# Two modulation vectors formed on TensorE instead of VectorE, and the tables of angles made before them

## The chip, the cores and the metric

The kernel runs on one core of one Trainium2 chip. The metric is the device time of one execution in microseconds (us), lower is better. All weights lie in HBM; activations stay in SBUF.

## The reference

Two layers. In each, four times over, a modulation vector set is made from one conditioning vector `c` and a weight of 1024 x 3072:

```
def adaln(c, w, b):
    m = jax.nn.silu(c) @ w + b
    shift, scale, gate = jnp.split(m, 3, axis=-1)
def modulate(x, shift, scale):
    return x * (1.0 + scale[:, None, :]) + shift[:, None, :]
...
    h = modulate(x, shift, scale)
    y = ab_mixer(h, ...)            # layer 0; layer 1: retention_mixer
    x = layer_norm(ALPHA * x + (1.0 + gate) * y, g, b)
    ... the same again around hier_moe(h, ...)
```

`x` is 256 tokens by 1024. The mixer of layer 0 projects `h` by `w_in` (short convolution and latent attention with rotary angles, whose cos and sin come from `positions`); layer 1 is a retention mixer with rotary angles of its own. Each layer ends in a mixture of 32 experts. Everything is computed in fp32.

## The kernel before, in words

The kernel is one program written by hand for five engines, each with its own list of instructions; semaphores order them. TensorE, VectorE, ScalarE, GpSimd and SyncE appear as PE, DVE, ACT, POOL and SP in the profile.

The twelve vectors (shift, scale and gate for each of four sublayers) are called thirds. Third m is `silu(c)` times a weight piece of 1024 x 1024, which is loaded as eight blocks of 128 x 1024 (512 KB), numbered n = 8m to 8m+7; `ada_buf(n)` is the block's place in the SBUF arenas `M` and `W`. In `ada_sum(n)` VectorE multiplies block n by its column of `c_silu` and adds it into an accumulator (L1453 for the first block of a third, L1457 for the others). After eight of them TensorE sums the accumulator over partitions by a product with ones (`third` on PE, L962). VectorE then picks the vector out of PSUM (`third` on DVE, L1467 and L1472), and adds the bias (L1476, L1479) into `mod_c`. Third 7 alone is made another way, by `third_direct`: TensorE multiplies each block by `c_rep`, which holds `silu(c)` repeated over 32 columns, four 32-column products for a block, which write four partition groups (L978).

SyncE issues the large loads in one order: `c`, blocks 0 to 3, the table of constants `cst`, `x`, blocks 4 to 15, then the first mixer's weights (`w_low` at L595, convolution and up-projection weights), blocks 16 to 23, and so on. From block 8 on, a block's load waits until the buffer it goes to has been read, by a count in `ada_used` (L518). Blocks 20 and later have four buffers among them, so block 20 waits for VectorE's sum of block 16.

ScalarE issues 21 small loads (positions, gains, biases, norm vectors, the gate biases; L789 to L797) on its own DMA queue, and all of them count into one semaphore, `small_ld`. TensorE waits for the full count before it transposes the gain rows (L1149) and the positions (L1151) to columns; VectorE waits for it before it casts the positions (L1720).

The start then runs so. VectorE sums blocks 0 to 15, casts the positions, finishes thirds 0 and 1, and makes the even banks of `hT` (the modulated, transposed `x`; `h_banks(0)`, L1498) while ScalarE makes the odd ones (L734). TensorE then starts the low-rank projection (L1157), and beside it VectorE makes the tables of angles (L1736 to L1746), whose sines ScalarE takes (L803, L804). After that come convolution products (L1165), the turned low-rank rows (L1180, L1768), and VectorE's sums of blocks 16 to 23.

Of the kernel before, what the change touches and what calls it, by code (L numbers as in the profile page):

```python
# [20 lines left out]
ACT = mybir.ActivationFunctionType  # L21
# [7 lines left out]
P = 128  # L29
# [3 lines left out]
KD = D // P  # L33
# [26 lines left out]
DIRECT = LATE - KD  # L60
# [100 lines left out]
def build(nc, a, out):  # L161
    ctx = ExitStack()
    with ctx:
# [7 lines left out]
        W = sb("W", [P, 24576])  # L171
# [56 lines left out]

        def sums(n):

            return n - KD if n > DIRECT else n

        def ada_loaded(n):

# [162 lines left out]
        probT = M[:, 5704:6472].rearrange("p (b c) -> p b c", b=2)  # L397
        soft = M[:, 6472:6600]
        low_sq = M[:, 6600:6856]
        c_rep = M[:, 256:512].rearrange("p (k r) -> p k r", k=KD)  # L400


# [110 lines left out]
        def _(sp):  # L513
            def load_ada(n):

                ring = 8 if n < FIRST + RING else RING if n < LATE else 2
                if n >= 8 and n not in (DIRECT, DIRECT + 5, DIRECT + 6, DIRECT + 7, LATE, LATE + 1):
                    sp.wait_ge(ada_used, sums(n - ring + 1))  # L518
                s, u, k = n // KD // 3, n // KD % 3, n % KD
                ld, _ = ada_loaded(n)  # L520
                sp.dma_start(ada_buf(n), rows8(ada_w[s])[:, k, D * u:D * (u + 1)]).then_inc(ld, 16)
# [197 lines left out]
        def _(act):  # L719
# [8 lines left out]
            def h_banks(s):  # L728

                for bank in (1, 3):  # L730
                    act.wait_ge(xT_ps, 4 * s + bank + 1)
                    act.wait_ge(third_ready, 3 * s + 2)
                    for k in (2 * bank, 2 * bank + 1):
                        ins = act.activation(hT[:, k, :], PS[:, bank, 256 * (k % 2):256 * (k % 2) + 256], ACT.Identity,  # L734
                                             bias=mod_c[:, s, 0, k:k + 1], scale=mod_c[:, s, 1, k:k + 1])
                    ins.then_inc(hT_odd, 1)
# [42 lines left out]

            act.wait_ge(c_ld, 16)  # L780
            act.activation(c_silu[:, :], c_in[:, :], ACT.Silu).then_inc(c_silu_ready, 1)
            for dst, src in (
                (pos_i, a["positions"][0].rearrange("(t p) -> t p", p=P)),
                (gain_rows[0:16, :], a["ret_gn_g"][0].rearrange("(k p) -> k p", p=P)),
                (gain_rows[16:18, :], a["ab_q_norm_g"][0].rearrange("(k p) -> k p", p=P)),
                (gain_rows[18:19, :], a["ab_kv_norm_g"][0].rearrange("(k p) -> k p", p=P)),
                (gain_rows[19:31, :], a["ab_conv_w"][0].rearrange("j (c p) -> (j c) p", p=P)),
            ):
                act.dma_start(dst, src).then_inc(small_ld, 16)  # L789
# [7 lines left out]
                act.dma_start(gates[0:1, s, :], ada_b[s][2 * D:3 * D].unsqueeze(0)).then_inc(small_ld, 16)  # L797


            h_banks(0)  # L800

            act.wait_ge(angle_ready, 4)
            act.activation(trig_m[:, :, :, :], trig_m[:, :, :, :], ACT.Sin)  # L803
            act.activation(trig_r[:, :, :, :], trig_r[:, :, :, :], ACT.Sin).then_inc(trig_ready, 1)  # L804

            for t in range(TT):
                act.wait_ge(lowrank_sb, t + 1)
# [147 lines left out]
        def _(pe):  # L955
# [11 lines left out]
                        ins = pe.matmul(PS[:, bank + h, :], ones, acc[:, cut], start=True, stop=True)  # L967
                ins.then_inc(third_ps, 1)

            def third_direct(batch):  # L970

                if batch == 0:
                    pe.wait_ge(c_silu_ready, 2)
                pe.wait_ge(*ada_loaded(DIRECT + 4 * batch))
                for k in range(4 * batch, 4 * batch + 4):
                    block = ada_buf(DIRECT + k)
                    for j in range(4):
                        ins = pe.matmul(PS[32 * j:32 * (j + 1), 7, 0:256], c_rep[:, k, :], block[:, 256 * j:256 * (j + 1)],  # L978
                                        start=(k == 0), stop=(k == KD - 1))
                if batch:  # L980
                    ins.then_inc(third_ps, 1)

            def turn_x(s):

# [10 lines left out]
            def h_ready(s):  # L995
                pe.wait_ge(hT_even, 2 * (s + 1))
                pe.wait_ge(hT_odd, 2 * (s + 1))

            def router(l):

                s, n = 2 * l + 1, GROUPS + EXPERTS
                if l:
                    pe.wait_ge(third_ready, 11)
                pe.wait_ge(rw_ld, 64 * (l + 1))
                for k in range(KD):
                    if k % 2 == 0:
                        pe.wait_ge(hT_odd if k // 2 % 2 else hT_even, 2 * s + k // 4 + 1)
                    ins = pe.matmul(PS[0:n, LOGIT, 0:SEQ], router_w[:, k, :], hT[:, k, :], start=(k == 0), stop=(k == KD - 1))
                ins.then_inc(logitT_ps, 1)
                pe.wait_ge(logitT_sb, l + 1)  # L1010
                for t in range(TT):
                    ins = pe.transpose(PS[:, LOGIT + 1, 64 * t:64 * t + n], logitT[:, P * t:P * (t + 1)], ident[0:n, 0:n])
                ins.then_inc(logit_ps, 1)
                if l == 0:
                    third(6, 6)
                    third_direct(1)
                else:
                    third(11, 6)
                pe.wait_ge(mask_ready, l + 1)
                pe.matmul(PS[:, RANK, 0:32], upper, mask[:, 0, :], start=True, stop=True)  # L1020
                pe.matmul(PS[:, RANK, 32:64], ones, mask[:, 0, :], start=True, stop=False)
                pe.matmul(PS[:, RANK, 32:64], upper, mask[:, 1, :], start=False, stop=True).then_inc(rank_ps, 1)
                pe.matmul(PS[:, TOTAL, 0:32], ones, mask[:, 0, :], start=True, stop=False)
                pe.matmul(PS[:, TOTAL, 0:32], ones, mask[:, 1, :], start=False, stop=True).then_inc(total_ps, 1)
# [115 lines left out]
                            pe.wait_ge(d["added"], 4 * e + 2 * t + 2)  # L1140


            pe.wait_ge(in_ld, 32)
            turn_x(0)
            third(0, 4)
            third(1, 5)

            pe.wait_ge(small_ld, 16 * SMALL_LOADS)
            pe.transpose(PS[:, 7, 0:31], gain_rows, ident[0:31, 0:31])  # L1149
            pe.wait_ge(pos_rows, 1)  # L1150
            pe.transpose(PS[:, 7, 32:34], pos_r, ident[0:TT, 0:TT]).then_inc(columns_ps, 1)  # L1151
            h_ready(0)
            pe.wait_ge(lowrank_ld, 16)

# [118 lines left out]
                    third(5, 4)  # L1273


            third_direct(0)
            turn_x(1)
            router(0)
            experts(0)
# [157 lines left out]
        def _(dve):  # L1437
# [274 lines left out]
                    normal(s, t)  # L1712

            dve.wait_ge(c_silu_ready, 1)
            for n in range(2 * KD):
                ada_sum(n)


            dve.wait_ge(small_ld, 16 * SMALL_LOADS)
            dve.tensor_copy(pos_r, pos_i).then_inc(pos_rows, 1)  # L1720
            third(0, 4)
            third(1, 5)
            h_banks(0)
            dve.wait_ge(columns_ps, 1)
            ch.step(dve.tensor_copy(gains[:, :], PS[:, 7, 0:31]))
            dve.tensor_copy(pos_f[:, :], PS[:, 7, 32:34]).then_inc(columns_sb, 1)
# [4 lines left out]
            for trig, at, half, tmp in ((trig_m, C_INVM, ROPE // 2, M[:, 0:32]), (trig_r, C_INVR, DK // 2, M[:, 0:128])):  # L1731
                n = tmp.shape[1]
                flat = [trig[:, u].rearrange("p t c -> p (t c)") for u in range(2)]
                ang, turns = M[:, 128:128 + n], M[:, 256:256 + n]
                for t in range(TT):
                    ch.step(dve.tensor_scalar(ang[:, half * t:half * (t + 1)], cst[:, at:at + half], pos_f[:, t:t + 1], None, ALU.mult))  # L1736
                ch.hold()
                for u, quarter in ((0, 0.25), (1, 0.0)):
                    ch.link(dve.tensor_scalar(turns, ang, float(1 / TWO_PI), quarter, ALU.mult, ALU.add))
                    ch.link(dve.tensor_scalar(turns, turns, ROUND, None, ALU.add))  # L1740
                    ch.link(dve.tensor_scalar(turns, turns, -ROUND, None, ALU.add))
                    ch.link(dve.scalar_tensor_tensor(tmp, turns, -PI_A, ang, ALU.mult, ALU.add))
                    ch.link(dve.scalar_tensor_tensor(tmp, turns, -PI_B, tmp, ALU.mult, ALU.add))
                    ch.link(dve.scalar_tensor_tensor(tmp, turns, -PI_C, tmp, ALU.mult, ALU.add))
                    ch.link(dve.tensor_scalar(tmp, tmp, float(quarter * TWO_PI), SIN_MAX, ALU.add, ALU.min))
                    dve.tensor_scalar(flat[u], tmp, -SIN_MAX, None, ALU.max).then_inc(angle_ready, 1)  # L1746
                    tables += 1
                    dve.wait_ge(angle_ready, tables)
            for t in range(TT):
                dve.wait_ge(lowrank_ps, t + 1)  # L1750
                dve.tensor_copy(low[:, t, :], PS[:, t, 0:LOWRANK]).then_inc(lowrank_sb, 1)
# [231 lines left out]
        def _(pool):  # L1983
# [32 lines left out]
            for i, n in enumerate(SHARED):  # L2016
                acc = ada_acc(n // KD)
                pool.wait_ge(ada_scaled, i + 1)
                pool.wait_ge(ada_used, n)
                pool.tensor_tensor(acc, acc, ada_buf(n), ALU.add).then_inc(ada_used, 1)  # L2020
            x_with_gain(0)
            x_with_gain(1)
# [25 lines left out]
```

## Time and profile before

| | |
|---|---|
| median of three runs | 891.9 us (891.2 to 896.87) |
| the profiled execution | 892.67 us |
| its span, first to last instruction | 890.9 us |
| TensorE busy | 745.3 us, 84% |
| VectorE busy | 402.7 us, 45% |
| ScalarE busy | 207.2 us, 23% |
| DMA | 307.72 MB, mean 345 GB/s |
| chain that ended last | TensorE 47%, DMA 29%, VectorE 10%, GpSimd 6% |

The span is the time between the first and the last instruction; the profiled execution's own time is 1.77 us longer, for what lies around it. The chain that ended last is followed back from the last instruction through what released each one; an engine that is busy but not on it costs nothing there. Two of the DMA queues matter here: q1 carries the loads that SyncE issues, q10 the small ones that ScalarE issues.

### The profile page before, as it was taken

Reading aid. Unit: us, or ns where it says so; the run is one execution under the profiler, and the core shown is the slowest. Engines: PE = TensorE matmul, PEld = TensorE weight load, DVE = VectorE, ACT = ScalarE, POOL = GpSimd, SP = SyncE. Lnnn points to the kernel's source line nnn. Section 1 sums busy time; section 2 is a strip of 40 time slices with the busy share of each in tenths; the row PEclk is TensorE's granted clock in tenths of the full one; section 3 lists DMA queues with packets and bytes.
Section 4 is the critical chain, followed back from the end, with each engine's and each line's share of the span. In section 5 each row is a group of like instructions: output and inputs, shape, how many; then the busy total and the mean of one; then the engine's idle time right before and its main releaser. Section 6 shows DMA issues by size and latency. Waiting matters only on the chain.

```text
span 890.9 us, 11750 instructions
## 1 busy us (share of the span) xinstructions
PE 745.3 (84%) x4896; PEld 510.6 (57%) x4896; DVE 402.7 (45%) x726; ACT 207.2 (23%) x411; POOL 112.5 (13%) x52
## 2 busy tenths in 40 slices
PE   1498889899997877877988899989689999877874
PEld 1276764475665535533666688868566666545531
DVE  5957967731111001107798987985551111011005
ACT  0025341121111101102315345554122111011100
POOL 1000231020000000303297400000020000000130
PEclk9599999999999999998999999989979999999997
DMA  9989799999999999996875798767588999999994
GB/s 343 392 305 327 241 345 372 409 408 408 409 409 409 408 410 409 408 402 203 307 267 205 259 324 299 272 225 309 206 349 338 409 408 408 409 409 409 409 409 168
DMA packets 94384, 307.72 MB, mean 345 GB/s; under 512 B 10965, under 2 KB 12022, under 8 KB 94202
## 3 DMA queue, kind: packets, MB, share of 16 engines
q1 hardware_dynamic: 92016, 306.85, 89.7%
q8 instruction: 40, 0.66, 0.3%
q10 hardware_dynamic: 2314, 0.10, 0.2%
q14 instruction: 14, 0.11, 0.0%
HBM read 305.89 MB, written 1.05 MB: 345 GB/s over the span
## 4 chain that ended last, share of the span: by engine, by line
PE 47%; DMA 29%; DVE 10%; POOL 6%; ACT 3%; issue 3%; SPq 1%; DVEq 0%; ACTq 0%; POOLq 0%
DMA W<-in_moe_w_gate 14%; PE PS L1071 8%; PE PS L1036 8%; DMA W<-in_moe_w_down 5%; PE PS L1046 4%; PE PS L1108 3%; PE PS L1268 3%; DMA M<-in_ada_mix_w 3%; PE PS L1345 2%; PE PS L1346 2%; PE PS L1347 2%; DMA M<-in_moe_w_gate 2%; DVE M L1457 2%; DMA gates<-in_moe_w_gate 2%; PE PS L1397 2%
## 5 line engine op out<-in xcount | busy, mean ns | idle before, releaser
L1036 PEld LDWEIGHTS PS<-M,x 128*128 128x128 f32 x512 | 123.2, 335 | 8.5 <-issue 6.3
L1036 PE MATMUL PS<-M,x 128*128 128x128 f32 x512 | 126.2, 408 | 2.0 <-DVE M L1626 2.0
L1651 DVE TENSOR_TENSOR M<-M,PS 128x256 f32<-128x256 f32 x16 | 9.7, 607 | 226.1 <-ACT M L763 226.1
L1071 PE MATMUL PS<-W,M 128*32 128x256 f32 x1344 | 84.5, 399 | 24.7 <-DMA W<-in_moe_w_gate 14.8
L1071 PEld LDWEIGHTS PS<-W,M 128*32 128x32 f32 x1344 | 46.3, 114 | 64.8 <-issue 30.7
L1418 DVE TENSOR_TENSOR w_lo<-W,w_hi 128x1024 fp32r<-128x1024 f32 x50 | 76.3, 1562 | 7.9 <-ACT w_hi L881 7.8
L1345 PE MATMUL PS<-w_hi,h_hi 128*128 128x512 f32 x176 | 70.2, 399 | 7.0 <-DVE w_lo L1418 7.0
L755 ACT ACTIVATE M<-PS,mod_c 128x128 f32<-128x128 f32 x128 | 48.2, 457 | 102.3 <-PE PS L1036 102.3
L881 ACT ACTIVATE w_hi<-W 128x1024 fp32r<-128x1024 f32 x50 | 52.1, 1059 | 79.8 <-PE PS L1347 50.0
L763 ACT ACTIVATE M<-PS 128x256 f32<-128x256 f32 x16 | 6.1, 384 | 270.9 <-PE PS L1071 270.9
L1346 PE MATMUL PS<-w_lo,h_hi 128*128 128x512 f32 x176 | 68.6, 390 | 0.0
L1347 PE MATMUL PS<-w_hi,h_lo 128*128 128x512 f32 x176 | 68.6, 390 | 0.0
L1999 POOL TENSOR_TENSOR x<-x,ln_g 128x1024 f32<-128x1024 f32 x6 | 15.2, 2526 | 395.2 <-PE PS L1036 360.3
L1108 PE MATMUL PS<-W,M 128*32 128x512 f32 x384 | 47.4, 632 | 16.9 <-DVE M L1654 12.9
L1046 PE MATMUL PS<-M 128*128 128x512 f32 x128 | 61.1, 621 | 0.0
L1654 DVE COPY M<-PS 128x512 f32<-128x512 f32 x16 | 11.1, 691 | 102.2 <-PE PS L1097 102.2
L1071 PE MATMUL PS<-M 128*32 128x256 f32 x640 | 43.2, 388 | 14.2 <-DMA M<-in_moe_w_gate 9.6
L1457 DVE SCALAR_TENSOR_TENSOR M<-M,c_silu 128x1024 f32<-128x1024 f32 x34 | 43.6, 1283 | 16.5 <-DMA M<-in_ada_mix_w 7.8
L1165 PE MATMUL PS<-hT,W 128*128 128x256 f32 x192 | 46.0, 389 | 0.0
L1645 DVE TENSOR_TENSOR M<-PS,gates 128x512 f32<-128x512 f32 x32 | 22.1, 691 | 50.8 <-PE PS L1108 50.8
L1071 PEld LDWEIGHTS PS<-M 128*32 128x32 f32 x640 | 23.3, 111 | 35.6 <-issue 18.8
L1345 PEld LDWEIGHTS PS<-w_hi,h_hi 128*128 128x128 f32 x176 | 33.0, 188 | 16.8 <-DVE w_lo L1418 10.1
(284 smaller groups left out, 1061.8 us busy)
## 6 DMA issues: line engine op xcount, KB each, us to landing
W<-in_moe_w_down SPq DMA_DIRECT2D x24, 2048.0 KB, 23.8
W<-in_moe_w_up SPq DMA_DIRECT2D x20, 2048.0 KB, 23.4
W<-in_moe_w_gate SPq DMA_DIRECT2D x19, 2048.0 KB, 24.0
W<-in_ret_w_in SPq DMA_DIRECT2D x24, 1024.0 KB, 6.3
M<-in_moe_w_gate SPq DMA_DIRECT2D x8, 2048.0 KB, 21.1
M<-in_ada_mix_w SPq DMA_DIRECT2D x31, 512.0 KB, 6.8
M<-in_ada_ffn_w SPq DMA_DIRECT2D x24, 512.0 KB, 5.8
M<-in_moe_w_up SPq DMA_DIRECT2D x6, 2048.0 KB, 23.9
```

What stands on the lines that cost most here:

```text
L755: ins = act.activation(xselT[:, k, :], PS[:, GATH[k // 4], P * (k % 4):P * (k % 4) + P], ACT.Identity, bias=mod_c[:, 2 * l + 1, 0, k:k + 1 ...
L881: act.activation(w_hi[q % 4][:, :], raw, ACT.Copy).then_inc(w_hi_ready, 1)
L1036: ins = pe.matmul(o, xk[:, t, k, :], sel[b][:, t].rearrange("p e s -> p (e s)"), start=(t == 0), stop=(t == TT - 1))
L1046: ins = pe.matmul(PS[:, Z[2 * h + t], :], turn[b][:, 2 * P + P * t:2 * P + P * (t + 1)], y_sb[:, HALF * h:HALF * (h + 1)], start=(q % QUAD ...
L1071: ins = pe.matmul(PS[SLOTS * e:SLOTS * (e + 1), GU, FE * u:FE * (u + 1)], xselT[:, k, SLOTS * e:SLOTS * (e + 1)], w[e][:, FE * kk:FE * (kk ...
L1108: ins = pe.matmul(PS[SLOTS * e:SLOTS * (e + 1), DOWN[h], :], turn[b][:, P * k + SLOTS * e:P * k + SLOTS * (e + 1)], w[e][:, HALF * h:HALF ...
L1165: ins = pe.matmul(PS[:, bank, 256 * half:256 * half + 256], w_conv[j][:, k, P * c:P * (c + 1)], hT[:, k, :], start=(k == 0), stop=(k == KD ...
L1345: pe.matmul(PS[:, n % 4, :], h_hi[:, tok], hi[:, k, :], start=(kk == 0), stop=False)
L1346: pe.matmul(PS[:, n % 4, :], h_hi[:, tok], lo[:, k, :], start=False, stop=False)
L1347: ins = pe.matmul(PS[:, n % 4, :], h_lo[:, tok], hi[:, k, :], start=False, stop=(kk == KD - 1))
L1418: eng.tensor_tensor(w_lo[q % 4][:, :], half_raw(q)[0], w_hi[q % 4][:, :].bitcast(F32), ALU.subtract)\
L1457: dve.scalar_tensor_tensor(acc, ada_buf(n), c_silu[:, k:k + 1], acc, ALU.mult, ALU.add).then_inc(ada_used, 1)
```

## The change

Thirds 0 and 1 are made by `third_direct`, which now takes the third, the PSUM bank, the repeated vector and the blocks; a second repeated vector `c_rep0` is written by one ScalarE instruction at the start. VectorE's sixteen sums of blocks 0 to 15 go. On TensorE the eight blocks of third 0 come first, then `turn_x(0)` (the transposes of `x`), the wait for `small_ld` with the two small transposes, and then the eight blocks of third 1. On VectorE the tables of angles come before thirds 0 and 1 and `h_banks(0)`; on ScalarE the sines come before its `h_banks(0)`. The counts in `ada_used` are adapted, since the last block of a direct third counts in `third_ps`.

```
-            return n - KD if n > DIRECT else n
+            return n - (n >= KD) - (n >= 2 * KD) - (KD if n > DIRECT else 0)
...
+        c_rep0 = W[:, 9984:10240].rearrange("p (k r) -> p k r", k=KD)
...
-                    sp.wait_ge(ada_used, sums(n - ring + 1))
+                    if n - ring in (KD - 1, 2 * KD - 1):
+                        sp.wait_ge(third_ps, (n - ring + 1) // KD)
+                    else:
+                        sp.wait_ge(ada_used, sums(n - ring + 1))
...
             act.activation(c_silu[:, :], c_in[:, :], ACT.Silu).then_inc(c_silu_ready, 1)
+            act.wait_ge(c_silu_ready, 1)
+            act.activation(c_rep0, c_silu[:, :].unsqueeze(2).broadcast_to((P, KD, 32)), ACT.Copy).then_inc(c_silu_ready, 1)
...
-            h_banks(0)
-
             act.wait_ge(angle_ready, 4)
             act.activation(trig_m[:, :, :, :], trig_m[:, :, :, :], ACT.Sin)
             act.activation(trig_r[:, :, :, :], trig_r[:, :, :, :], ACT.Sin).then_inc(trig_ready, 1)
+
+            h_banks(0)
...
+            def third_direct(m, bank, rep, blocks):
+
+                for k in blocks:
+                    n = KD * m + k
+                    pe.wait_ge(*ada_loaded(n))
                     for j in range(4):
+                        ins = pe.matmul(PS[32 * j:32 * (j + 1), bank, 0:256], rep[:, k, :], ada_buf(n)[:, 256 * j:256 * (j + 1)],
                                         start=(k == 0), stop=(k == KD - 1))
+                    if k == KD - 1:
+                        ins.then_inc(third_ps, 1)
+                    elif m < 2:
+                        ins.then_inc(ada_used, 1)
...
+            pe.wait_ge(c_silu_ready, 2)
+            third_direct(0, 4, c_rep0, range(KD))
             pe.wait_ge(in_ld, 32)
             turn_x(0)
-            third(0, 4)
-            third(1, 5)
-
             pe.wait_ge(small_ld, 16 * SMALL_LOADS)
             pe.transpose(PS[:, 7, 0:31], gain_rows, ident[0:31, 0:31])
             pe.wait_ge(pos_rows, 1)
             pe.transpose(PS[:, 7, 32:34], pos_r, ident[0:TT, 0:TT]).then_inc(columns_ps, 1)
+            third_direct(1, 5, c_rep0, range(KD))
             h_ready(0)
...
             dve.wait_ge(c_silu_ready, 1)
-            for n in range(2 * KD):
-                ada_sum(n)
-
-
             dve.wait_ge(small_ld, 16 * SMALL_LOADS)
             dve.tensor_copy(pos_r, pos_i).then_inc(pos_rows, 1)
-            third(0, 4)
-            third(1, 5)
-            h_banks(0)
             dve.wait_ge(columns_ps, 1)
...
                     dve.wait_ge(angle_ready, tables)
+            third(0, 4)
+            third(1, 5)
+            h_banks(0)
             for t in range(TT):
                 dve.wait_ge(lowrank_ps, t + 1)
```

TensorE's list before, from its first product to the low-rank projection:

```order
L991 MATMUL PS<-cst,x 128x128 x16
L962 MATMUL PS<-M,cst 32x256 x8
L1149 MATMUL PS<-cst,M 128x31
L1151 MATMUL PS<-cst,M 128x2
L1157 MATMUL PS<-W,hT 128x416 x16
```

and the same stretch now (L983 is `third_direct`, L998 `turn_x`, L1155 and L1157 the two small transposes, L1164 the low-rank projection):

```order
L983 MATMUL PS<-M,W 32x256 x16
L983 MATMUL PS<-W 32x256 x16
L998 MATMUL PS<-cst,x 128x128 x16
L1155 MATMUL PS<-cst,M 128x31
L1157 MATMUL PS<-cst,M 128x2
L983 MATMUL PS<-M,W 32x256 x16
L983 MATMUL PS<-W 32x256 x16
L1164 MATMUL PS<-W,hT 128x416 x16
```

The two small transposes, and with them the wait for the small loads, now stand ahead of third 1's 32 products.

VectorE's list now, with the semaphores waited for, from its first instruction to the first table row, and from the last table row to the pick of third 1 (L1724 is the cast of the positions, L1747 the last step of a table, L1475 and L1480 the pick):

```order
1 L1724 CAST M<-M 2x128 [waits small_ld,c_silu_ready]
2 L1726 COPY gains<-PS 128x31 [waits columns_ps]
3 L1727 COPY pos_f<-PS 128x2
4 L1737 TENSOR_SCALAR M<-cst,pos_f 128x16 [waits columns_sb,dve_chain]
...
39 L1747 TENSOR_SCALAR trig_r<-M 128x128 [waits dve_chain]
40 L1475 TENSOR_TENSOR W<-PS,cst 128x256 [waits third_ps,angle_ready]
41 L1480 TENSOR_REDUCE column<-W 128x8 [waits column_made]
42 L1484 TENSOR_TENSOR mod_c<-column,bias_c 128x8 [waits column_made]
43 L1475 TENSOR_TENSOR W<-PS,cst 128x256 [waits third_ps]
```

The cast is VectorE's first instruction, and the whole of the tables stands between it and the pick of third 0.

## Rows read from the trace of the kernel before

**Rows 1.** Windows: stretch, its us, busy us (count) by engine, PEclk, DMA share, GB/s.

```profile
57.00:61.00 4.00, 4.00 (x21) 3.54 (x20) 3.72 (x5) 0.10 (x1) 0.00 (x0) 1.00 0.25 62
61.00:118.00 57.00, 49.71 (x252) 38.67 (x251) 48.03 (x96) 25.86 (x73) 7.99 (x4) 1.00 0.84 283
118.00:156.00 38.00, 36.57 (x133) 20.94 (x133) 26.06 (x38) 8.15 (x18) 8.47 (x4) 0.96 0.99 373
156.00:401.00 245.00, 206.98 (x1749) 130.55 (x1747) 48.59 (x136) 33.78 (x83) 14.93 (x6) 0.97 1.03 408
```

**Rows 2.** Chain that ended last, 28 to 76 us: start, length, what.

```profile
35.49 14.08 PE PS L1157 x32
...
63.83 5.39 DMA M<-in_ada_mix_w
```

**Rows 3.** Timeline of VectorE, 28 to 36 us: start, length, engine, line, operation.

```profile
26.80 4.06 DVE L1457 SCALAR_TENSOR_TENSOR M<-W,c_silu,M 128x1024 f32<-128x1024 f32 x3
30.78 0.21 DVE L1720 CAST M<-M 2x128 f32<-2x128 int32 x1
30.92 0.41 DVE L1467 TENSOR_TENSOR W<-PS,cst 128x256 f32<-128x256 f32 x1
...
33.39 1.90 DVE L1498 TENSOR_SCALAR hT<-PS,mod_c 128x256 f32<-128x256 f32 x4
35.20 0.18 DVE L1725 COPY gains<-PS 128x31 f32<-128x31 f32 x1
```

**Rows 4.** Timeline, last table row of VectorE.

```profile
44.23 0.23 DVE L1746 TENSOR_SCALAR trig_r<-M 128x128 f32<-128x128 f32 x1
```

**Rows 5.** Timeline of ScalarE's DMA issues, the last of 21.

```profile
17.45 0.27 ACTq L797 DMA_DIRECT2D gates<-in_ada_ffn_b  x1
```

**Rows 6.** Tile c_in: time from issue to landing of its one small load.

```profile
DMA to landing us min/median/max: 1.6/1.6/1.6
```

**Rows 7.** DMA queues, 8 to 28 us: packets, MB, share of the 16 engines.

```profile
q1 hardware_dynamic: 2130, 7.77, 98.8%
q10 hardware_dynamic: 2078, 0.07, 6.3%
```

**Rows 8.** DMA queues, 30 to 30.25 us: the last window with q10.

```profile
q10 hardware_dynamic: 1, 0.00, 0.2%
```

**Rows 9.** DMA, 30.25 to 30.5 us: all packets, of both queues.

```profile
DMA packets 61, 0.10 MB, mean 406 GB/s; under 512 B 0, under 2 KB 61, under 8 KB 61
```

**Rows 10.** Timeline of TensorE: transposes of x, position transpose, part of third 7's products.

```profile
13.16 3.68 PE L991 MATMUL PS<-cst,x 128*128 128x128 f32 x16 [13.16 <-DMA x<-in_x]
...
32.06 0.24 PE L1151 MATMUL PS<-cst,M 2*128 2x2 f32 x1
...
174.42 1.91 PE L978 MATMUL PS<-M 128*32 128x256 f32 x32
```

**Rows 11.** Windows of 2 us, columns as in group 1.

```profile
18.00:20.00 2.00, 0.00 (x0) 0.00 (x0) 1.90 (x3) 0.00 (x0) 0.00 (x0) 1.00 1.05 390
...
22.00:24.00 2.00, 0.00 (x0) 0.00 (x0) 1.82 (x2) 0.00 (x0) 0.00 (x0) 0.50 1.05 390
...
40.00:42.00 2.00, 2.00 (x5) 1.01 (x5) 1.76 (x8) 0.00 (x0) 0.00 (x0) 0.78 1.02 394
```

**Rows 12.** Timeline of weight loads in the low-rank projection, 39 to 42 us.

```profile
39.78 0.33 PEld L1157 LDWEIGHTS PS<-W,hT 128*128 128x128 f32 x1 [0.36 <-issue]
40.47 0.33 PEld L1157 LDWEIGHTS PS<-W,hT 128*128 128x128 f32 x1 [0.36 <-issue]
...
41.37 0.19 PEld L1157 LDWEIGHTS PS<-W,hT 128*128 128x128 f32 x1 [0.16 <-issue]
41.72 0.19 PEld L1157 LDWEIGHTS PS<-W,hT 128*128 128x128 f32 x1 [0.16 <-issue]
```

**Rows 13.** Timeline of SyncE's issues: blocks 16 to 23, and of these 20 to 23.

```profile
35.97 28.19 SPq L521 DMA_DIRECT2D M<-in_ada_mix_w  x8
...
59.65 4.50 SPq L521 DMA_DIRECT2D M<-in_ada_mix_w  x4
```

More of the change, by code:

```diff
@@ L968, in third @@
                 ins.then_inc(third_ps, 1)
[L970 to L976, printed above, removed]
+            def third_direct(m, bank, rep, blocks):
+                for k in blocks:
+                    n = KD * m + k
+                    pe.wait_ge(*ada_loaded(n))
                     for j in range(4):
-                        ins = pe.matmul(PS[32 * j:32 * (j + 1), 7, 0:256], c_rep[:, k, :], block[:, 256 * j:256 * (j + 1)],
+                        ins = pe.matmul(PS[32 * j:32 * (j + 1), bank, 0:256], rep[:, k, :], ada_buf(n)[:, 256 * j:256 * (j + 1)],
                                         start=(k == 0), stop=(k == KD - 1))
-                if batch:
-                    ins.then_inc(third_ps, 1)
+                    if k == KD - 1:
+                        ins.then_inc(third_ps, 1)
+                    elif m < 2:
+                        ins.then_inc(ada_used, 1)
             def turn_x(s):
@@ L1015, in router @@
                     third(6, 6)
-                    third_direct(1)
+                    third_direct(7, 7, c_rep, range(4, KD))
                 else:
@@ L1273, in _ @@
                     third(5, 4)
-            third_direct(0)
+            pe.wait_ge(c_silu_ready, 3)
+            third_direct(7, 7, c_rep, range(4))
             turn_x(1)
@@ L2018, in _ @@
                 pool.wait_ge(ada_scaled, i + 1)
-                pool.wait_ge(ada_used, n)
+                pool.wait_ge(ada_used, sums(n))
                 pool.tensor_tensor(acc, acc, ada_buf(n), ALU.add).then_inc(ada_used, 1)
```

## The prediction, on record before the changed kernel ran

> **What bounds the kernel now.** I read the stretches first [rows 1]. From 156 to 401 us the DMA engines are full (share 1.03, 408 GB/s), so there the end depends on when the loads could start, not on arithmetic. Before that they are not full: 0.99 from 118 to 156, 0.84 from 61 to 118, and in 57 to 61 us only 0.25 at 62 GB/s. The order of issue tells why: blocks 16 to 23 go out over 28.19 us from 35.97, the last four only from 59.65 [rows 13], because block 20 waits for VectorE's sum of block 16. Every later load of SyncE stands behind block 20.
>
> Then the chain of waits [rows 2]: from 35.49 TensorE's low-rank projection stands on it for 14.08 us; behind it come convolution products, the turn of the low-rank rows and the sums of blocks 16 to 19, then a wait of 5.39 us for the next blocks. The start is thus one line, start of the low-rank projection, sum of block 16, load of block 20, everything else. From 57 us on nothing is tied to anything outside that line, since the loads issued ahead of it are done by then. **A shift of the projection's start goes to the end of the kernel whole.** What the change is worth is read at one place: when does L1157 start, now 35.49 us?
>
> What released it [rows 3]: VectorE's sums end at 30.86 (26.80 plus 4.06), the cast of the positions starts at 30.78, the picks of thirds 0 and 1 at 30.92, `hT` at 33.39. From the first pick to the projection it is 35.49 - 30.92 = 4.57 us. The tables run afterwards, from the copy at 35.20 [rows 3] to 44.23 + 0.23 = 44.46 [rows 4], 9.26 us beside the projection, whose 14.08 us hide them. They cost nothing today.
>
> **When the small loads are there.** In the new order the tables need the positions, so `small_ld`, at full count. ScalarE issues its last small load at 17.45 [rows 5], but its queue q10 is far from done: from 8 to 28 us it moved 2078 packets with 0.07 MB, beside 2130 packets of q1 [rows 7]. The packets go nearly one for one, and each of q10's waits behind a large one of q1. Its last packet falls in 30.00 to 30.25 us [rows 8]; the window behind that has 61 packets and none under 512 B [rows 9]. So T, the time of the full count, is 30.0 at the earliest and 30.78, where the cast ran, at the latest. I take 30.25. SyncE's loads don't change, so neither does the pace of q10.
>
> The Trainium skill, "DMA: Bandwidth & Descriptors", section "Anatomy of one DMA", gives a fixed cost of about 2.0 us per DMA beside bytes over bandwidth, for the software path. By it the last small load would be in at about 19.5 us (an estimate from that page), which is the case of my second rival; the rows above speak against it, and the sum goes by them.
>
> **The change, part by part.**
>
> 1. Sixteen sums leave VectorE. They ended at 30.86, half a microsecond after T. What replaces them as VectorE's first work, the cast, waits for T. Gain on the path: none.
>
> 2. Cast, position transpose, tables, picks and `hT` now form one line behind T. The cast takes 0.21 [rows 3], the transpose 0.24 [rows 10]: 0.45 without hand-overs is the low bound. The high one is today's 32.30 - 30.78 = 1.52, when TensorE had third 1's sum ahead of it. TensorE stands idle this time, so I take 0.65, near the low end. The tables add 9.26, picks and `hT` 4.57. Sum: 30.25 + 0.65 + 9.26 + 4.57 = 44.73, against 35.49: **9.24 us later**. The bounds give 44.28 (8.8 later) and 46.13 (10.6 later).
>
> 3. Third 0 on TensorE. Four blocks (32 instructions) of the same form took 1.91 us at full clock [rows 10], 0.48 a block, 0.96 at half. A block of 0.52 MB at q1's 7.77 MB in 20 us lands every 1.35 us, so the products hide under the loads. `x` was in at 13.16 [rows 10]; the four blocks behind it end about 18.6, third 0 by 19.6. `turn_x(0)` (3.68 us, twice that at half clock) then ends by 27 at worst, before T. Cost nothing; if T were early, this would be the bound.
>
> 4. Third 1 on TensorE now waits behind the wait for `small_ld`: it starts near 30.9 and takes 8 x 0.96 = 7.7 us at half clock, to 38.6. Its pick follows tables and first pick, 30.9 + 9.3 + 1.2 = 41.4. The tables cover it with 2.8 us to spare; were they gone, third 1 would be the bound.
>
> 5. Blocks 16 to 19 need blocks 8 to 11 read, now by 30.9 + 4 x 0.96 = 34.8, still before SyncE comes to them at 35.97 [rows 13]. Blocks 12 to 15 wait for TensorE's reads of 4 to 7, which are shorter than VectorE's sums. Nothing.
>
> 6. ScalarE writes `c_rep0` before its DMA issues: at least the 0.2 us of an instruction that small, at most about 0.5 with its wait. q10 has a backlog of 12 us, so I count nothing and keep 0.5 for the range. Its sines come earlier, on an idle engine.
>
> 7. TensorE's clock. In the projection the weight loads start 0.69 us apart (39.78, 40.47) and later 0.35 apart (41.37, 41.72) [rows 12]; the granted clock rose from 0.5 within 40 to 42 us [rows 11], so 5.4 us ran at 1.2 GHz, the rest at 2.4. All at full clock the 32 would take 11.2, 2.9 less. After the transposes ended at 16.84 the clock stood at 1.00 in 18 to 20 and at 0.50 in 22 to 24: it fell within 5.2 us of idleness, a few short products aside. Now TensorE idles from 38.6 to 44.7, 6.1 us. I expect it at half again and the projection at 14.1; the half-clock part may be 2.5 us shorter or 1.2 longer, which is -1.3 to +0.6 us.
>
> The Trainium skill, "TensorE: Matmul & The Clock Gate", section "What's actually happening", says that the throttled state is the default and activity lifts it. Third 1's products are activity just before the projection, and whoever reads it so gains up to 2.9 us; that is my first rival. The rows of the idle gap are why it isn't the forecast.
>
> Sum against the profiled execution: 892.67 + 9.24 = 901.9. The median of the runs shown, 891.9, is 0.8 below the profiled one, so **901.1 us** is predicted. With bounds and clock: -0.4 - 1.3 and +1.4 + 0.6, 899.4 to 903.1; ScalarE's 0.5 makes it 903.6. A measurement of this kernel tells about 1% (8.9 us, so 900.8) from no change, and the forecast lies on that line.
>
> **Rivals.**
>
> A. The clock stays full through the projection. For it: 7.7 us of products shortly before. Against: the 6.1 us gap. 901.1 - 2.9 = 898.2, within 1%. Chance 0.10.
>
> B. Not slower: the small loads are in early. It decides from T below 35.49 - 14.48 = 21.0. With `c`'s load as the pattern, 1.6 us from issue to landing [rows 6], T is 19.1, and TensorE's order decides: transposes of `x` done at 23.3, small ones at 23.8, tables at 33.1, projection at 37.6, 2.1 later; with the clock kept, 0.8 earlier. 891.1 to 894.0. Against it stand all of q10's rows. Chance 0.04.
>
> C. The shift is taken up downstream. From 61 to 118 us the DMA engines idle 16% of 57 us, 9 us, which a later start could fill. For it: that room exists. Against: each load there waits for a count that the shifted line itself raises. 891.9, within 1%. Chance 0.07.
>
> D. Worse than the bounds, as where q10 is slowed by more than 0.5 us: above 903.6. Chance 0.05.
>
> **The numbers.** The forecast has 0.74; some two thirds of it lie above 900.8. Slower by over 1%: 0.74 x 0.66 + 0.05 = 0.54. Within 1%: 0.25 + 0.10 + 0.07 + 0.03 = 0.45. Faster: 0.01, since no case has a mechanism of 9 us. The range takes in A and the forecast with its bounds: 897.5 to 904.
>
> **What the changed profile would show.** q10's last packet near 30.3 and VectorE's first instruction, the cast, right after it: step 1. The last table row at about 40.2, `hT` from 42.6, projection from 44.7: step 2. Third 1's products ending before 41: step 4; where they end later, the pick waits for TensorE. Clock 0.5 when the projection starts: step 7. Block 20 issued near 69 us, and the DMA gap before it some 9 us longer, with the later stretches moved but not stretched: the pass-through. It would be wrong if the cast ran near 20 us (B), or if the 156 us mark did not move (C).

## The result

The changed kernel takes 902.33 us (median of four runs, 900.44 to 909.1) against 892.27 us for the kernel before (four runs, 891.2 to 896.87). The ratio is 1.0112 with a 95% interval of 1.0084 to 1.014: some 10 us slower. The ratios here and below leave out single runs that a disturbance lengthened and are not the quotient of the two medians, so the two can differ. The forecast was 901.1 us and a range of 897.5 to 904.

The profiled execution of the changed kernel took 900.44 us with a span of 898.6, 7.7 us more than before. VectorE's work fell by 19.0 us, TensorE's grew by 11.4, and the bytes are the same, as these lines of its profile page show (busy us, share of the span, instructions; then packets of all DMA queues):

```profile
PE 756.7 (84%) x5008; PEld 514.6 (57%) x5008; DVE 383.7 (43%) x710; ACT 207.1 (23%) x412; POOL 109.9 (12%) x52
...
DMA packets 94384, 307.72 MB, mean 342 GB/s; under 512 B 10965, under 2 KB 12022, under 8 KB 94202
```

VectorE has 19 us less to do and the kernel is 10 us slower. Where the time goes is seen in VectorE's timeline at the start (start, length, engine, line, operation, then the idle time before it and what ended it):

```profile
30.78 0.22 DVE L1724 CAST M<-M 2x128 f32<-2x128 int32 x1 [30.78 <-DMA gates<-in_ada_ffn_b]
31.35 0.19 DVE L1726 COPY gains<-PS 128x31 f32<-128x31 f32 x1 [0.35 <-PE PS L1157]
...
40.41 0.23 DVE L1747 TENSOR_SCALAR trig_r<-M 128x128 f32<-128x128 f32 x1
40.67 0.42 DVE L1475 TENSOR_TENSOR W<-PS,cst 128x256 f32<-128x256 f32 x1
...
43.15 1.90 DVE L1506 TENSOR_SCALAR hT<-PS,mod_c 128x256 f32<-128x256 f32 x4
```

VectorE did nothing for 30.78 us, until the last of ScalarE's small loads, `gates` from `in_ada_ffn_b`, had landed. Then the tables ran to 40.64, and only then the picks that make `hT`. In [rows 3] the first pick ran at 30.92. TensorE's timeline has the other end of the line:

```profile
30.72 0.31 PE L1155 MATMUL PS<-cst,M 31*128 31x31 f32 x1 [8.54 <-DMA gates<-in_ada_ffn_b]
31.05 0.26 PE L1157 MATMUL PS<-cst,M 2*128 2x2 f32 x1
31.24 3.49 PE L983 MATMUL PS<-M,W 128*32 128x256 f32 x32
34.56 1.90 PE L983 MATMUL PS<-W 128*32 128x256 f32 x32
45.24 12.83 PE L1164 MATMUL PS<-W,hT 128*128 128x416 f32 x32 [8.78 <-DVE hT L1506]
57.91 7.07 PE L1172 MATMUL PS<-hT,W 128*128 128x256 f32 x32
```

The projection starts at 45.24 instead of 35.49 [rows 2], after 8.78 us in which TensorE waited for `hT`. Third 1's products are done at 36.46, long before they are needed. What this does to the loads is seen in SyncE's issues and in the windows (columns as in group 1):

```profile
68.16 4.50 SPq L526 DMA_DIRECT2D M<-in_ada_mix_w  x4
```

```profile
57.00:61.00 4.00, 4.00 (x19) 3.16 (x18) 0.85 (x4) 1.76 (x5) 0.00 (x0) 1.00 0.09 33
61.00:70.00 9.00, 9.00 (x46) 7.95 (x45) 5.29 (x11) 1.12 (x3) 0.00 (x0) 1.00 0.11 28
...
70.00:127.00 57.00, 49.92 (x258) 38.58 (x256) 47.67 (x95) 26.45 (x76) 8.69 (x4) 1.00 0.85 284
...
165.00:410.00 245.00, 207.79 (x1751) 131.54 (x1753) 48.03 (x135) 33.71 (x83) 14.90 (x6) 0.94 1.03 408
```

Block 20 goes out at 68.16 instead of 59.65 [rows 13], and from 57 to 70 us the DMA engines move 28 to 33 GB/s, where before the gap was over at 61 [rows 1]. Behind it the stretches of 57 and 245 us, laid 9 us later, show the same shares as in [rows 1]: moved, not stretched.

The bytes moved say the same. The kernel before had moved 29.95 MB by 87.8 us and 79.94 MB by 224.8; the changed kernel had moved 29.91 MB by 95.7 and 79.92 MB by 232.5. Near the end the two stand so (first the kernel before, 0 to 858.7 us, then the changed kernel, 0 to 866.5 us):

```profile
DMA packets 92085, 299.93 MB, mean 349 GB/s; under 512 B 10818, under 2 KB 11875, under 8 KB 91905
DMA packets 92078, 299.92 MB, mean 346 GB/s; under 512 B 10818, under 2 KB 11875, under 8 KB 91897
```

The same bytes come 7.9, 7.7 and 7.8 us later: the shift made at the start is neither taken up nor added to on the way.

### The profile page after: what moved, and what is told of

Same layout as the page of the kernel before. It is cut to its first block, busy times and chain, and to the rows that moved or that the text cites. A ratio compares the mean times of both kernels' runs of the same rounds, so it can differ in the third digit from the quotient of the medians.

```text
span 898.6 us, 11946 instructions
## 1 busy us (share of the span) xinstructions
PE 756.7 (84%) x5008; PEld 514.6 (57%) x5008; DVE 383.7 (43%) x710; ACT 207.1 (23%) x412; POOL 109.9 (12%) x52
## 4 chain that ended last, share of the span: by engine, by line
PE 43%; DMA 32%; DVE 13%; issue 4%; POOL 3%; SPq 2%; ACTq 2%; ACT 2%; DVEq 0%; POOLq 0%
DMA W<-in_moe_w_gate 8%; DMA W<-in_moe_w_up 8%; PE PS L1043 7%; PE PS L1078 7%; DMA W<-in_moe_w_down 6%; PE PS L1053 3%; PE PS L1115 3%; PE PS L1275 3%; DMA M<-in_moe_w_gate 3%; PE PS L1353 2%; PE PS L1355 2%; PE PS L1354 2%; DMA gates<-in_moe_w_up 2%; PE PS L1405 2%; PE PS L1407 2%
## 5 line engine op out<-in xcount | busy, mean ns | idle before, releaser
L1078 PE MATMUL PS<-W,M 128*32 128x256 f32 x1344 | 81.0, 386 | 24.8 <-DMA W<-in_moe_w_gate 12.9
L1053 PEld LDWEIGHTS PS<-M 128*128 128x128 f32 x128 | 24.5, 202 | 34.2 <-issue 31.6
## 6 DMA issues: line engine op xcount, KB each, us to landing
M<-in_moe_w_gate SPq DMA_DIRECT2D x8, 2048.0 KB, 21.1
```

What stands on the lines that cost most here:

```text
L1053: ins = pe.matmul(PS[:, Z[2 * h + t], :], turn[b][:, 2 * P + P * t:2 * P + P * (t + 1)], y_sb[:, HALF * h:HALF * (h + 1)], start=(q % QUAD ...
L1078: ins = pe.matmul(PS[SLOTS * e:SLOTS * (e + 1), GU, FE * u:FE * (u + 1)], xselT[:, k, SLOTS * e:SLOTS * (e + 1)], w[e][:, FE * kk:FE * (kk ...
```

## Experiments

The theory: one line runs from the full count of the small loads through tables, picks and `hT` to the projection, and from there to the end; its length is what the change costs. The rivals are that TensorE's new order or the direct products cost, and that a shift is or isn't taken up downstream. Ratios are against runs of the kernel before on the same chip. The medians of before lay at 893.88, 892.93 and 893.52 us in the three groups of runs (e1 to e4, e5 to e8, e9 to e11).

**e1, the tables put back.**

```
             dve.tensor_copy(pos_r, pos_i).then_inc(pos_rows, 1)
+            third(0, 4)
+            third(1, 5)
+            h_banks(0)
             dve.wait_ge(columns_ps, 1)
...          (tables)
-            third(0, 4)
-            third(1, 5)
-            h_banks(0)
```

with ScalarE's sines behind its `h_banks(0)` again.

> The change with VectorE's tables and ScalarE's sines put back behind hT; TensorE's order stays as changed (third 1 behind the wait for small_ld). Theory (one line behind T = 30.7): the tables' 9.3 us leave the line, and the end of third 1's products takes their place as the bound. They ran from 31.24 to 36.46 in the changed kernel, so the pick of third 1 starts at 36.6, hT is done at 39.8, the projection starts at 39.9, 4.4 later than before, 5.3 earlier than changed. If the clock is still full then (3.4 us of idleness), the projection takes 11.2 instead of 14.1 and its end is 1.5 behind that of before: 893.8 us. With the clock fallen 896.7. Rival (the tables are not what costs, but TensorE's new order is): no better than the change, 900 to 902.

Ratio 1.0019 (0.9992 to 1.0046), medians 897.24 against 893.88 us, single runs 892.48 to 906.2, a wide spread. Its profiled execution:

```profile
34.67 2.76 PE L983 MATMUL PS<-W 128*32 128x256 f32 x32
40.91 14.25 PE L1164 MATMUL PS<-W,hT 128*128 128x416 f32 x32 [3.48 <-DVE hT L1506]
```

Third 1's products end at 37.43 and now bound the start, as the theory said; the projection begins 4.3 us sooner than in the changed kernel. The clock had fallen by then (14.25 us instead of the hoped-for 11.2). By the ratio, 8 of the 10 us are gone with the place of the tables and their sines alone; the medians would make it nearer 7. The rival (900 to 902) falls.

The profiled execution itself is one of the long ones, 901.4 us, although its projection began early. It had moved 29.92 MB by 93.0 us, 5.2 later than the kernel before, but 79.92 MB only by 233.9, 9.1 later. It lost some 4 us between the two marks, well behind the part that the edit touches. What it lost them to is not shown. So a trace is read here for when the start's steps ran, and what an edit is worth is taken from the ratio of all runs.

**e2, only the direct products left:** as e1, and `third_direct(1, ...)` ahead of TensorE's wait for `small_ld`.

> As the run before, and third 1's products stand ahead of the wait for small_ld too: only the direct products are left of the change. Theory: third 1 ends about 30.5, the picks start at 30.8 after the small loads, as before, the projection at 35.4. TensorE's products at some 80% of the time up to 30.5 may keep the clock, then the projection takes 11.2 to 12.8 instead of 14.1: 889.4 to 891.0 us. Rival (direct products cost by themselves, by what they do to loads or clock): above 893.

Ratio 0.9983 (0.9965 to 1.0001), median 892.58 us. The direct products by themselves cost nothing; whether they gain 0.2% these runs don't settle. Expected was more of a gain. In its trace the loads of blocks 12 to 15 set the pace, the last two blocks' products ran at half clock, and the projection began at 36.14, with the clock at half:

```profile
29.36 1.08 PE L983 MATMUL PS<-W 128*32 128x256 f32 x8 [0.51 <-DMA W<-in_ada_mix_w]
30.72 1.08 PE L983 MATMUL PS<-W 128*32 128x256 f32 x8 [0.28 <-DMA W<-in_ada_mix_w]
...
36.14 14.29 PE L1164 MATMUL PS<-W,hT 128*128 128x416 f32 x32 [4.04 <-ACT hT L739]
```

VectorE's sums ended at 30.86 [rows 3]; products that end at 31.8 are no sooner. Both only follow the loads.

**e3, third 1 ahead of the wait, tables still first.**

> The change with third 1's products moved ahead of the wait for small_ld, the tables still first on VectorE. Theory: the tables bound the line, third 1 had 5 us to spare, so the projection starts at 45.2 as in the changed kernel. TensorE idles from 31.3 on, so the clock is half at the start and the projection takes 12.8 to 14.1: 900.4 to 902 us. Rival (the wait ahead of third 1 is the cost): 896 us or less.

Ratio 1.011 (1.0072 to 1.0148), the changed kernel's own. The projection began at 45.68 and took 13.66 us. Where third 1's products stand does nothing as long as the tables stand ahead of the picks.

**e4, the rows' own semaphore.**

```
-                act.dma_start(dst, src).then_inc(small_ld, 16)
+                act.dma_start(dst, src).then_inc(rows_ld, 16)
...
-            pe.wait_ge(small_ld, 16 * SMALL_LOADS)
+            pe.wait_ge(rows_ld, 16 * 5)
...
-            dve.wait_ge(small_ld, 16 * SMALL_LOADS)
+            dve.wait_ge(rows_ld, 16 * 5)
...
+            dve.wait_ge(small_ld, 16 * (SMALL_LOADS - 5))
             third(0, 4)
```

> The change with a semaphore of its own for the five small loads that are issued first (positions and gain rows); VectorE waits for the other sixteen only ahead of the picks. This is rival B made real. Theory: the five land long before TensorE has ended the transposes of x at 22.2, so the columns are there at 22.9, the tables end at 32.2, hT at 36.6, the projection starts at 36.8, 1.3 later than before; with 6 us of idleness ahead of it the clock is half for part of it (12.8 to 14.1 us): 892.3 to 893.6 us. Rival (the first loads on the queue are late as well, or the tables cost in another way): 900 us.

Ratio 1.001 (0.9992 to 1.0027). In the trace VectorE's cast, last table step and first pick, and TensorE's small transpose and projection:

```profile
9.32 0.22 DVE L1725 CAST M<-M 2x128 f32<-2x128 int32 x1 [9.32 <-DMA M<-in_ab_conv_w]
...
30.38 0.23 DVE L1748 TENSOR_SCALAR trig_r<-M 128x128 f32<-128x128 f32 x1
31.29 0.42 DVE L1476 TENSOR_TENSOR W<-PS,cst 128x256 f32<-128x256 f32 x1 [0.69 <-DMA gates<-in_ada_ffn_b]
```

```profile
21.01 0.24 PE L1156 MATMUL PS<-cst,M 31*128 31x31 f32 x1
...
35.87 14.43 PE L1165 MATMUL PS<-W,hT 128*128 128x416 f32 x32 [4.16 <-ACT hT L740]
```

The order of work is that of the changed kernel, tables first; only what the tables wait for is another. The five loads were there at 9.32 us, the tables ended at 30.61, and the picks waited until 31.29 for the other sixteen loads. The projection starts 0.4 us later than before, and of the 10 us all but about one are gone (0.9 us left, -0.7 to 2.4). The tables' place costs because of the full count, not by itself: where they end before the count that the picks need anyhow, they stay nearly free.

**e5, everything early:** as e4, with the bias of sublayer 0 among the early loads, the two small transposes between blocks 3 and 4 of third 0, and VectorE's wait for the others behind `h_banks(0)`.

> The change with the five first small loads and the bias of sublayer 0 on a semaphore of their own, the two small transposes put between blocks 3 and 4 of third 0, and VectorE's wait for the other loads behind hT. Theory: columns at 14 us, tables done at 23.5 under the loads, third 1's products end about 30.5, its pick and hT at 33.8; w_low, issued near 20.2 and 13.5 us on the way, lands then too: projection at 34.0 at a clock that is still full, 11.2 us, end at 45.2 to 46.5 against 49.56 before. With a shift that goes through whole: 888 to 889.5 us. Rival (C, the DMA engines take the shift up): 892.

Ratio 1.0004 (0.998 to 1.0027): the expected gain of 3 to 5 us is missing. The chain and TensorE's windows (here: length, busy, PEclk, DMA share, GB/s) say where it went:

```profile
20.17 14.50 DMA W<-in_ab_w_in
34.67 0.14 issue
34.81 14.08 PE PS L1166 x32
```

```profile
31.00:32.00 1.00, 0.06 (x4) 1.00 1.05 404
32.00:33.00 1.00, 0.00 (x0) 1.00 1.05 405
33.00:34.00 1.00, 0.00 (x0) 0.68 1.06 396
34.00:35.00 1.00, 0.19 (x1) 0.50 1.05 386
```

`hT` was there at 34.4, but `w_low` landed at 34.67: the load is the bound, 0.7 us ahead of before and no more. And the clock fell between 33 and 34 us, after some 2.3 us without products, so the projection took as long as before. The end of the projection moved by 0.7 us, not by 3 to 4.

**e6 and e7, a delay in the kernel before.** Nothing of the change is in these.

```
+            dve.wait_ge(in_ld, 32)
+            for _ in range(12):
+                ch.link(dve.tensor_scalar(M[:, 3000:3944], cst[:, :], 1.0, None, ALU.mult))
             third(0, 4)
             third(1, 5)
             h_banks(0)
```

and with `range(6)` in e7.

> The kernel before with twelve VectorE copies of 128 x 944 chained between the sums and the picks (their result is not used). Nothing of the change is in it; it delays the projection by some 12 x 0.73 = 8.8 us. Theory (a shift of the projection's start goes to the end whole): 901 us, give or take 1.5 for the clock in the projection. Rival C (taken up downstream): under 896.

> The same with six copies: a delay of some 4.4 us. Theory: 896.7 us, give or take 1.5. Rival C: 892 to 894.

```profile
31.01 8.19 DVE L1723 TENSOR_SCALAR M<-cst 128x944 f32<-128x944 f32 x12
...
39.23 0.42 DVE L1467 TENSOR_TENSOR W<-PS,cst 128x256 f32<-128x256 f32 x1
```

```profile
30.86 4.06 DVE L1723 TENSOR_SCALAR M<-cst 128x944 f32<-128x944 f32 x6
34.95 0.42 DVE L1467 TENSOR_TENSOR W<-PS,cst 128x256 f32<-128x256 f32 x1
```

The first pick moved from 30.92 to 39.23 and to 34.95, by 8.3 and 4.0 us. The ratios are 1.0088 (1.0053 to 1.0123) and 1.0044 (1.0022 to 1.0067), which at 892.9 us is 7.9 us (4.7 to 11.0) and 3.9 us (2.0 to 6.0). Both are what a delay gives that reaches the end whole, and rival C, which has it taken up, falls. The intervals alone would also allow that a part is lost (4.7 of 8.3 us); against that stand the bytes of the changed kernel, late by the same 8 us from 88 us to the end. The changed kernel's 9.75 us of later start and its 10 us (7.5 to 12.5) lie on the same line.

**e8, the clock kept in the gap:** eight unused products of 128 x 512 on TensorE between third 1 and the wait for `hT` (each stands in the trace as two instructions).

> The change with eight products of 128 x 512 on TensorE between third 1 and the wait for hT (their result is not used), about 0.86 us each at full clock, to 43.4 us, so that TensorE doesn't idle there. Theory: the clock is full when the projection starts at 45.2, and it takes 11.2 instead of 12.8 us: 1.6 less than the changed kernel, 898.8 us. Rival (the clock's share in the projection doesn't reach the end): 900.4 as the change.

```profile
37.39 7.13 PE L1160 MATMUL PS<-x,cst 128*128 128x512 f32 x16
45.19 11.41 PE L1166 MATMUL PS<-W,hT 128*128 128x416 f32 x32 [0.66 <-DVE hT L1508]
```

In the trace it is as expected: the projection takes 11.41 us, 1.4 less than in the changed kernel. The ratio, 1.0097 (1.0063 to 1.0131), is 0.15% below the changed kernel's and not told apart from it. The clock's share is shown in the stage; at the end it is too small for these runs.

**e9, e5 with four such products.**

> The version with the small rows early (e5) plus four products of 128 x 512 between third 1 and the wait for hT (result not used), 0.86 us each at full clock. In e5's trace TensorE idled from 31.1 to 34.8, the granted clock fell within 33 to 34 us, and the projection took 14.08 us. Theory (the clock at the projection's start is what e5 lacks): projection 34.8 to 46.0 instead of 48.9, so 2.9 us less than e5 in its profile, and the median some 2 below that of before: ratio 0.996 to 0.998. Rival (the end doesn't follow the projection below a shift of zero, since the loads of blocks 16 to 19 end near 57 us anyhow): ratio 0.999 to 1.001, with the start of VectorE's sum of block 16 moved and the start of its turn by the angles not.

```profile
31.93 5.85 PE L1162 MATMUL PS<-x,cst 128*128 128x512 f32 x8
37.62 11.34 PE L1168 MATMUL PS<-W,hT 128*128 128x416 f32 x32
```

Ratio 0.9985 (0.9966 to 1.0004). In this execution the clock had already fallen during third 1, the four products took 5.85 us instead of 3.4 and put the projection off by 2.8 us; the full clock gave 2.7 of these back, and the projection ended at 48.96, as in e5 (48.89). The expectation failed on the clock's state at 31 us: 1.00 in e5's execution, 0.50 in this one, though the work up to there is the same.

**e10, e9 with the sums of blocks 16 to 19 ahead of the wait for the turned rows; e11, the kernel before with only these sums moved.**

```
+            for n in range(2 * KD, 2 * KD + 4):
+                ada_sum(n)
             dve.wait_ge(lowT_ps, 1)
...
-            for n in range(2 * KD, 3 * KD):
+            for n in range(2 * KD + 4, 3 * KD):
```

> As the run before, with VectorE's sums of blocks 16 to 19 ahead of its wait for the turned low-rank rows. The blocks are there from about 53.5 us on, one each 1.4 us, and TensorE needs those rows only at the end of its convolution products, near 60. Theory: block 20 is issued near 55 instead of 59, the DMA gap closes, VectorE's sums of 20 to 23 end near 66 instead of 70.7; what then bounds the turn by the angles is TensorE's up-projection. 2 to 4 us less than e9: ratio 0.992 to 0.995. Rival (gap not on the path): as e9.

> The kernel before with only VectorE's sums of blocks 16 to 19 ahead of its wait for the turned low-rank rows; nothing of the change. Theory: block 20 goes out near 55 instead of 59.65, ratio 0.995 to 0.998. Rival (gap not on the path): 1.000.

e10: ratio 0.9981 (0.9962 to 0.9999), median 891.63 against 893.52 us, the only version whose interval lies below 1, and barely; among eleven versions one such interval is weak evidence of a gain. e11: 0.9985 (0.9967 to 1.0002), above the 0.995 to 0.998 that was expected, though the interval reaches into it, and not told apart from no change. In e10's trace block 20 went out at 56.76 instead of 59.65, not near 55, since block 16 itself lands only at 55.4, not at 53.5 as I had it:

```profile
55.44 1.28 DVE L1463 SCALAR_TENSOR_TENSOR M<-M,c_silu,gates 128x1024 f32<-128x1024 f32 x1 [2.07 <-DMA M<-in_ada_mix_w]
```

The 2 to 4 us below e9 that I expected were not there. Block 20 went out 2.3 us sooner than in e9 (59.04), and in e11 at 57.38, 2.3 us sooner than before. Passed on whole, that would give e11 a ratio of 0.9974; its interval holds this and 1 as well. So whether an earlier start reaches the end as a later one does, these runs don't settle.

## Why the prediction held, and what was off

- **Step 1, no gain from the sums that leave, and T.** Held. q10's last packet fell in 30.00 to 30.25 us, as in [rows 8], and the waits ended at 30.72 and 30.78. I had put T at 30.25, the time of the packet. The count was full half a microsecond later, at the upper bound I had named; this half is the whole miss of the start, since the other parts of step 2 nearly cancel.
- **Step 2, the line.** Hand-over and transposes 0.57 (predicted 0.65), tables 31.35 to 40.64, 9.29 (9.26), picks and `hT` 40.67 to 45.24, 4.57 (4.57). The start of the projection is 45.24, predicted 44.73.
- **Step 3, third 0 under the loads.** Held; a block took 1.08 us, and the transposes of `x` were over at 22.2. By that length TensorE ran at half clock there: a lone block took 1.08 us in e9 and e4 where the granted clock was 0.50 (at 29 to 31 us), and 0.64 us in e5 where it was 1.00 (at 26.51). The 1.00 that this profile prints for 4 to 19 us does not fit these lengths. The 3.68 us of the transposes before, which step 3 doubles for half clock, were near half clock already: the same sixteen took 2.03 us in e4, where they began at 19.05 behind blocks of 0.65 us.
- **Step 4, third 1 covered by the tables.** Held, with more room than said: the products ended at 36.46, not 38.6, because the clock rose between 34 and 35 us. e1 showed what I had said of the cover: without it third 1 is the bound.
- **Steps 5 and 6.** Nothing seen on the path: ScalarE's issues came 0.3 us later and q10 ended in the same quarter microsecond. SyncE came to block 16 at 36.91 instead of 35.97, which step 5 had at nothing; it stayed off the path, since the sum of block 16 ran only at 66.86.
- **Step 7, the clock.** The state was right: 0.50 when the projection began. The length was off: 12.83 us against 14.1, because the clock was back between 48 and 49 us. The 1.25 us lie at the edge of the -1.3 to +0.6 that I had kept. In the profiled execution this outweighs the late T: its projection ended 8.5 us later than before, not 9.2, and its span grew by 7.7.
- **The pass-through.** Sum of block 16 at 66.86, block 20 at 68.16, 8.5 us later; e6 and e7 show the rule without the change.
- **The number.** The median came 1.2 us above the forecast, the profiled execution 1.5 below the 901.9 of the sum. The forecast took 0.8 us off the sum because the median before lay below the profiled execution; of the changed kernel's four runs (900.44 to 909.1) the profiled one was the shortest. So the mechanism was right, and that the last microsecond fits is partly luck.
- **Rivals.** A: shown wrong in the trace, and worth 1.4 us where e8 made it true. B: e4 shows what it would have been, 1.001, at the spot where I had put it (no gain); its projection began at 35.87, not 37.6, as the transposes of `x` were over at 21.1 instead of 23.3 and the picks came with the full count. C: against it stand e6, e7 and the bytes. D: not seen; q10 ended where it had before.

The last small load landed 13.0 us after its issue (17.72 to 30.72), not the 1.6 us that rival B took, on a queue whose packets took turns with the large ones, 2079 to 2131 from 8 to 28 us. The Trainium skill, "DMA: Bandwidth & Descriptors", section "Queues, rings and completion order", says that a DMA engine goes round between the queues it has work for, packet by packet; the trace agrees in these counts.

## What to carry to other kernels

Before work is moved ahead, look up what its inputs wait for: a semaphore that counts many loads is as late as the last of them, and here one cast of two rows of positions waited for the gate biases of the last sublayer. A semaphore for the loads needed first took back all but about one of the 10 us. Work that lies beside a longer operation on another engine is free where it is. Moved ahead of that operation's input it costs its full length, unless it can start early enough to end, as in e4, before something else that the input waits for.

## What the runs showed of the hardware

- Small loads beside a saturated queue were served one packet for one: 2079 packets of q10, 0.07 MB in all, and 2131 of q1 in 20 us. Their last was issued at 17.72 us, its packet moved before 30.25, and the wait on it ended at 30.72, almost 0.5 us after the packet's window.
- When TensorE's clock fell after the last products differed: in the changed kernel it stood at 1.00 for at least 4.5 us after 36.46 and fell between 41 and 42; in e5 it fell between 33 and 34 after products to 31.1, in e1 between 39 and 40 after products to 37.4. By the clock the projection of 32 instructions took 11.3 to 14.4 us: in e5 it started 2.8 us sooner than in e9 and ended at the same time. The Trainium skill, "TensorE: Matmul & The Clock Gate", section "What's actually happening", says that the count of slow products at a start varies from run to run of the same kernel; no run here shows it, since each kernel has one trace.
